# Gate and up products of six feed-forwards with both parts of the activations in one matmul, and a double norm fed from x

## The diff under test

`hT_hi` and `hT_lo` become two halves of one buffer, so that one matmul of an upper weight block meets both (2 x 256 = 512 columns), with the hi x hi sum in a bank's first half and the hi x lo sum in its second. The lower weight block meets `hT_hi` alone, in the first half. Each of the four blocks of a group has a bank of its own, and the next group uses the same four. ScalarE copies the second halves to SBUF, VectorE adds the first halves. In the first group of a stage the order of the blocks is new. At the seam x itself is turned, with the product of both norms' weights as a column on 128 partitions, and the product of x and the final weights is made on GpSimd. Five of the six feed-forwards split their second weight tile in two halves, with waits for each half; f4 turns x ahead of the split, as f2 did.

```diff
-        hT_hi = sb("hT_hi", [P, KC, S], F32R)
-        hT_lo = sb("hT_lo", [P, KC, S], F32R)
+        hT = sb("hT", [P, 2, KC, S], F32R)
+        hT_hi, hT_lo = hT[:, 0], hT[:, 1]
...
-        TURNS_FIRST = ("sb", "sw", "f2")
+        TURNS_FIRST = ("sb", "sw", "f2", "f4")
+        HALVED = (0, 1, 2, 4, 5)
...
-             "f2": Turned("hf2", final_x, lambda c: [(final_y, c // 4)], AFTER_DOWN, gains_at=G_NORM2, cols=cols),
+             "f2": Turned("hf2", x, x_ready("f1"), BETWEEN_FFS, gains_at=G_FINAL, cols=cols),
...
 # TensorE, gate(k, g, part)
                 if first:
-                    places = [(j, q) for q in sorted(range(4), key=lambda q: t_.order.index(4 * part + q)) for j in range(4)]
+                    qs = sorted(range(4), key=lambda q: t_.order.index(4 * part + q))
+                    places = [(j, q) for some in ((qs[:2], qs[2:]) if part == 0 else (qs,)) for js in ((0, 1), (2, 3)) for q in some for j in js]
...
-                    b = (2 * g + j // 2) % 4
-                    start = j % 2 == 0 and cc == (t_.order[0] if first else 0)
-                    stop = j % 2 == 1 and cc == KC - 1
+                    start, stop = cc == (t_.order[0] if first else 0), cc == KC - 1
...
-                    last = passes(ps[:, b, S * (j % 2):S * (j % 2) + S], hi[:, q, s], lo[:, q, s],
-                                  hT_hi[:, cc, :], hT_lo[:, cc, :], start, stop)
+                    if not start:
+                        e.matmul(ps[:, j, 0:S], lo[:, q, s], hT_hi[:, cc, :], start=False, stop=False, skip_group_check=True)
+                    last = e.matmul(ps[:, j, :].rearrange("p (a s) -> p a s", a=2), hi[:, q, s], hT[:, :, cc, :], start=start, stop=stop,
+                                    skip_group_check=True)
+                    if start:
+                        last = e.matmul(ps[:, j, 0:S], lo[:, q, s], hT_hi[:, cc, :], start=False, stop=False, skip_group_check=True)
...
-                        bank_free[b] = (gated, (k, g)) if j // 2 else (gate_scaled, (k, g))
-                    if g == 1 and part == 0 and at == 7:
+                        bank_free[j] = (up_summed, (k, g)) if j // 2 else (gate_summed, (k, g))
+                    if g == 1 and part == 0 and at == (15 if k == 2 else 7):
                         row_sums(t_)
...
 # ScalarE
+            def gate_copy(k, g):
+                w.wait_ge(product, (f"f{k}", g, 0))
...
+                e.activation(acts[:, g % 2, :].rearrange("p (c s) -> p c s", c=2), ps[:, 0:2, S:2 * S], ACT.Copy
+                             ).then_inc(*gate_copied.inc((k, g)))
+            def up_copy(k, g):
...
+                e.activation(acts[:, 2 + g % 2, :].rearrange("p (c s) -> p c s", c=2), ps[:, 2:4, S:2 * S], ACT.Copy
+                             ).then_inc(*up_copied.inc((k, g)))
...
-                split(o_tiles[m][3] + 2)
+                split(o_tiles[m][3] + 2, 0)
+                split(o_tiles[m][3] + 2, 1)
...
 # VectorE
+            def gate_sum(k, g):
+                m = two(acts[:, g % 2, :])
+                w.wait_ge(gate_copied, (k, g))
+                e.tensor_tensor(m, m, ps[:, 0:2, 0:S], ALU.add).then_inc(*gate_summed.inc((k, g)))
...
-                        if k == 2:
+                        if k in HALVED:
+                            split(ups[0][1], 0)
                             turns_rest(t_)
-                            split(ups[0][1])
+                            split(ups[0][1], 1)
...
-                    split(ups[g][1] + 2)
+                    if g:
+                        split(ups[g][1] + 2)
+                    gate_sum(k, g)
                     if g:
                         gate(k, g)
+                    up_sum(k, g)
+                    if g:
                         multiply(k, g)
+                    else:
+                        split(ups[g][1] + 2)
...
 # GpSimd
+            def final_columns():
...
+                e.tensor_tensor(gains[:, G_FINAL:G_FINAL + KC], gains[:, G_FINAL:G_FINAL + KC], gains[:, G_NORM2:G_NORM2 + KC], ALU.mult
+                                ).then_inc(*final_gained.inc("columns"))
+            def times_gains():
+                for n in range(2):
+                    a = slice(512 * n, 512 * n + 512)
+                    w.wait_ge(added, ("f1", n, 1))
+                    for t in range(NT):
+                        last = e.tensor_tensor(final_x[:, t, a], x[:, t, a], final_gain[:, a], ALU.mult)
+                    last.then_inc(*final_y.inc(n))
```

More of the change, by code:

```diff
@@ L44 @@
 TILE = 2048
-G_ATTN, G_FFN, G_NORM2, G_MLAQ, G_MLAKV, NG = 0, 16, 32, 80, 84, 86
+G_ATTN, G_FFN, G_NORM2, G_MLAQ, G_MLAKV, NG, G_FINAL = 0, 16, 32, 80, 84, 86, 88
 C_IDENT, C_NAMASK, C_SWMASK, C_LATER, C_CAUSAL, C_ONES, C_COS, C_SIN, C_FREQ, C_CAP, C_ZERO = (
@@ L229, in program @@
         sb_scored, sb_later, sb_summed = (signal(n) for n in ("p_sb_scored", "p_sb_later", "p_sb_summed"))
-        hi_split, hi_turned, squared, silu_done, ff_hi_done, proj_a, exped, probs_a, lam_exped = (
-            signal(n) for n in ("a_w_hi", "a_hT_hi", "a_squared", "a_silu", "a_ff_hi", "a_proj", "a_exp", "a_probs", "a_lam"))
+        hi_split, hi_turned, squared, gate_copied, up_copied, silu_done, ff_hi_done, proj_a, exped, probs_a, lam_exped = (
+            signal(n) for n in ("a_w_hi", "a_hT_hi", "a_squared", "a_gate", "a_up_half", "a_silu", "a_ff_hi", "a_proj", "a_exp", "a_probs", "a_lam"))
         heads_squared = signal("a_heads_squared")
@@ L235, in program @@
             signal(n) for n in ("a_up", "a_heads", "a_lat_sq", "a_angle", "a_sb_abs", "a_sb_weights", "a_sb_parts"))
-        lo_split, lo_turned, row_done, gate_scaled, gated, ff_lo_done, added, proj_v, topped, probs_v = (
-            signal(n) for n in ("v_w_lo", "v_hT_lo", "v_row", "v_gate", "v_gated", "v_ff_lo", "v_added", "v_proj", "v_top",
+        lo_split, lo_turned, row_done, gate_summed, gate_scaled, up_summed, gated, ff_lo_done, added, proj_v, topped, probs_v = (
+            signal(n) for n in ("v_w_lo", "v_hT_lo", "v_row", "v_gate_sum", "v_gate", "v_up_sum", "v_gated", "v_ff_lo", "v_added", "v_proj", "v_top",
                                 "v_probs"))
@@ L243, in program @@
         lam_done, subln_done, v_angle, normed_v, sb_keep, sb_capped, final_y, final_x_done, neg_sunk, v_rows = (
-            signal(n) for n in ("v_lam", "v_subln", "v_angle", "v_normed", "v_sb_keep", "v_sb_capped", "v_final_y",
+            signal(n) for n in ("v_lam", "v_subln", "v_angle", "v_normed", "v_sb_keep", "v_sb_capped", "g_final_y",
                                 "v_final_x", "v_neg_sinks", "v_rows"))
         scaled, heads_scaled, sunk, rotated_sw = (signal(n) for n in ("g_scaled", "g_heads_scaled", "g_sunk", "g_rotated_sw"))
-        keys_scaled = signal("v_keys_scaled")
+        keys_scaled, final_gained = signal("v_keys_scaled"), signal("g_final_gain")
         halves, rstd, row_diagged, up_scaled, g_na, keys_copied, rotated_g, diff_g, mixed_g = (
@@ L312, in program @@
         AFTER_DOWN = [2, 3, 4, 5, 6, 7, 2, 3]
-        TURNS_FIRST = ("sb", "sw", "f2")
+        BETWEEN_FFS = [2, 3, 4, 5, 6, 7, 4, 5]
+        TURNS_FIRST = ("sb", "sw", "f2", "f4")
+        HALVED = (0, 1, 2, 4, 5)
         def x_ready(stage):
@@ L324, in program @@
              "f1": Turned("hf1", x, x_ready(1), [4, 5, 6, 7], AFTER_OUT, G_FFN + KC, cols),
-             "f2": Turned("hf2", final_x, lambda c: [(final_y, c // 4)], AFTER_DOWN, gains_at=G_NORM2, cols=cols),
+             "f2": Turned("hf2", x, x_ready("f1"), BETWEEN_FFS, gains_at=G_FINAL, cols=cols),
              "f3": Turned("hf3", x, x_ready("sb"), [4, 5, 6, 7], gains_at=G_NORM2 + 2 * KC, cols=cols),
-             "f4": Turned("hf4", x, x_ready("f3"), AFTER_DOWN, gains_at=G_NORM2 + 3 * KC, cols=cols),
+             "f4": Turned("hf4", x, x_ready("f3"), BETWEEN_FFS, gains_at=G_NORM2 + 3 * KC, cols=cols),
              "f5": Turned("hf5", x, x_ready("sw"), [4, 5, 6, 7], gains_at=G_NORM2 + 5 * KC, cols=cols)}
@@ L612, in sync_program @@
                     w.wait_ge(summed, (1, NU - 1))
-                    e.dma_start(final_gain, view_rows(i["final_norm"])).then_inc(*d_rows.inc("final"))
+                    e.dma_start(final_gain, view_rows(i["final_norm"])).then_inc(*d_rows.inc("final_row"))
+                    e.dma_start(gains[:, G_FINAL:G_FINAL + KC], i["final_norm"].rearrange("(c p) -> p c", p=P),
+                                allow_slow_non_contiguous=True).then_inc(*d_rows.inc("final"))
                 if n == ff_tiles[1][0][4][0] + 3:
@@ L672, in wait_split @@
             def wait_split(n, k):
-                w.wait_ge(lo_split, (0, k) if n == 0 else n)
+                halved = (n, 0) in lo_split.value and k < plan[n][0] // 2
+                w.wait_ge(lo_split, (0, k) if n == 0 else (n, 0) if halved else n)
             def keep_busy(n):
@@ L745, in gate @@
                     cc = 4 * part + q
-                    if first and cc == t_.order[2] and j == 0:
+                    if first and part == 0 and at == 8:
```

(94 more changed lines are left out.)

## The computation

```python
def swiglu(h, w_gate_up, w_down):
    gate, up = jnp.split(h @ w_gate_up, 2, axis=-1)
    return (jax.nn.silu(gate) * up) @ w_down
...
        x = x + (jax.nn.silu(h @ w_gate[l]) * (h @ w_up[l])) @ w_down[l]
    return rms_norm(x, final_norm)        # first stack ends here
...
        x = x + 0.5 * swiglu(rms_norm_2(x, norm_gains[i, 0]), ffn_w_gate_up[i, 0], ffn_w_down[i, 0])
```

## Baseline

| | |
|---|---|
| median of three runs | 1621.57 us |
| the profiled execution, its span | 1619.63 us, 1617.8 us |
| PE (TensorE matmul) busy | 1595.2 us, 99% |
| PEld (weight load) busy | 1455.6 us, 90% |
| DVE (VectorE) busy | 941.0 us, 58% |
| ACT (ScalarE) busy | 772.0 us, 48% |
| POOL (GpSimd) busy | 152.5 us, 9% |
| chain of work that ended last | PE 89%, ACT 4%, DVE 3%, POOL 2% |
| TensorE's granted clock | nine tenths or more in all 40 slices, mean 1.0 |

### Profiler output for the unedited kernel

One profiled execution on the slowest core, in us unless ns is written; L12 is line 12 of the kernel. 1 busy time (PEld: TensorE's weight loads), 2 busy tenths in 40 slices (PEclk: granted clock), 3 DMA queues, 4 the chain that ended last, 5 costly groups with the idle time before them and its releaser, 6 DMA issues.

```text
span 1617.8 us, 25821 instructions
## 1 busy us (share of the span) xinstructions
PE 1595.2 (99%) x11133; PEld 1455.6 (90%) x11133; DVE 941.0 (58%) x1147; ACT 772.0 (48%) x999; POOL 152.5 (9%) x193
## 2 busy tenths in 40 slices
PE   8999999999999999999999999999999999999998
PEld 7989999988899998899988889999999998689998
DVE  5866555567665555655556755555655557765554
ACT  5655444355553443544356764344544436654442
POOL 2241000022310000200000000000100004510000
PEclk9999999999999999999999999999999999999999
DMA  9534555643266565555545445555555553356562
GB/s 306 150 105 157 187 190 185 193 157 113 97 198 197 179 192 159 183 182 183 183 154 182 134 131 182 182 182 186 180 183 183 184 181 131 101 168 196 179 191 79
DMA packets 205661, 274.34 MB, mean 170 GB/s; under 512 B 13941, under 2 KB 172747, under 8 KB 205547
## 3 DMA queue, kind: packets, MB, share of 16 engines
q1 hardware_dynamic: 205406, 272.64, 52.4%
q10 hardware_dynamic: 140, 0.04, 0.0%
HBM read 271.53 MB, written 1.13 MB: 169 GB/s over the span
## 4 chain that ended last, share of the span: by engine, by line
PE 89%; ACT 4%; DVE 3%; POOL 2%; issue 1%; DMA 0%; SPq 0%; ACTq 0%; DVEq 0%
PE ps L658 27%; PE ps L659 27%; PE ps L660 27%; PE ps L849 1%; PE ps L859 1%; DVE w_lo L1562 1%; ACT junk L1218 1%; PE ps L879 1%; ACT hT_hi L1209 1%; ACT w_hi L1200 1%; ACT work L1478 1%; DVE w_lo L1566 1%; DVE work L2086 0%; DMA work<-in_t_table 0%; PE ps L873 0%
## 5 line engine op out<-in xcount | busy, mean ns | idle before, releaser
L1566 DVE TENSOR_TENSOR w_lo<-raw,w_hi 128x2048 fp32r<-128x2048 f32 (+1 forms) x203 | 466.9, 2301 | 432.4 <-ACT w_hi L1200 432.0
L658 PE MATMUL ps<-hT_hi,w_hi 128*128 128x256 f32 x2432 | 693.8, 285 | 2.4 <-DVE w_lo L1562 1.0
L659 PE MATMUL ps<-hT_lo,w_hi 128*128 128x256 f32 x2432 | 687.7, 283 | 0.0
L660 PE MATMUL ps<-hT_hi,w_lo 128*128 128x256 f32 x2432 | 687.7, 283 | 0.0
L1200 ACT ACTIVATE w_hi<-raw 128x2048 fp32r<-128x2048 f32 (+1 forms) x203 | 387.4, 1909 | 398.1 <-PE ps L660 397.1
L658 PEld LDWEIGHTS ps<-hT_hi,w_hi 128*128 128x128 f32 x2432 | 465.4, 191 | 8.7 <-issue 2.4
L659 PEld LDWEIGHTS ps<-hT_lo,w_hi 128*128 128x128 f32 x2432 | 465.6, 191 | 3.3 <-issue 0.5
L660 PEld LDWEIGHTS ps<-hT_hi,w_lo 128*128 128x128 f32 x2432 | 465.6, 191 | 0.0
L658 PE MATMUL ps<-w_hi,ffT 128*128 128x512 f32 x576 | 229.1, 398 | 0.0
L659 PE MATMUL ps<-w_lo,ffT 128*128 128x512 f32 x576 | 227.5, 395 | 0.0
L660 PE MATMUL ps<-w_hi,ffT 128*128 128x512 f32 x576 | 227.4, 395 | 0.0
(11 more groups left out here) (204 smaller groups left out, 1271.6 us busy)
## 6 DMA issues: line engine op xcount, KB each, us to landing
raw<-in_ffn_w_gate_up SPq DMA_DIRECT2D x176, 512.0 KB, 4.8
raw<-in_ffn_w_down SPq DMA_DIRECT2D x44, 1024.0 KB, 4.9
raw<-in_w_gate SPq DMA_DIRECT2D x44, 512.0 KB, 4.0
raw<-in_w_up SPq DMA_DIRECT2D x44, 512.0 KB, 5.1
raw<-in_w_down SPq DMA_DIRECT2D x22, 1024.0 KB, 4.9
raw<-in_w_in SPq DMA_DIRECT2D x18, 1024.0 KB, 5.8
raw<-in_sb_w_in SPq DMA_DIRECT2D x12, 1024.0 KB, 5.2
raw<-in_w_o SPq DMA_DIRECT2D x16, 512.0 KB, 4.3
```

Source lines behind the costliest of these rows:

```text
L658: e.matmul(o, a_hi, b_hi, start=start, stop=False)
L659: e.matmul(o, a_hi, b_lo, start=False, stop=False)
L660: return e.matmul(o, a_lo, b_hi, start=False, stop=stop)
L1566: e.tensor_tensor(lo, r, hi.bitcast(F32), ALU.subtract).then_inc(*lo_split.inc(n))
```

## On the chip

Change in run time: -1.2%.

The changed kernel takes 1600.93 us (median of four runs, 1599.28 to 1603.52) against 1621.72 us for the kernel before beside it. The ratio is 0.9875 with a 95% interval of 0.9863 to 0.9886. The forecast was 1607 us; the median lies 0.07 us under the range's low end of 1601, well within the spread of its own runs.

What follows compares the result with a forecast made beforehand. The prediction took TensorE to bound the kernel, with columns setting the pace: 1621.6 - 13.7 (merge) + 3 (first groups) - 3 (waits at the double norm and split halves) = 1607.9 us, taken as 1607, range 1601 to 1615.

Steps and rivals of the forecast that it cites:

- the seam: At the double norm and around the split halves: waits of 0.8, about 2 of 2.7, and 0.9 us go, some 3 us net.
- the merge: In gate and up, 2112 triples of 256s (0.360 us) become a 512 and a 256 (0.3535 us), removing about 13.7 us.
- the loss at first groups: After each first group no down matmuls cover the wait for banks: perhaps 0.5 us lost each, 3 us in all.
- What bounds the kernel: TensorE, busy 1595.2 of 1617.8 us; columns set the pace, weight loads are hidden, a 512 costs 0.0065 us less than two 256s.
- The added work: ScalarE copies and VectorE sums for gate and up in 66 groups: 0.63 and 0.69 us, some 87 us per engine, off the path.
- The slower product on GpSimd: At the double norm: what it gives back is taken off the waits that can go, leaving some 3 us gained.
- the third wait: TensorE's wait for the row factors at the double norm: about 2 of its 2.7 us can go.
- The way to slower: Sums queue behind a 2.3 us VectorE split, freeing banks late: 0.5 us in 60 groups, 30 us, time 1638; slower: 0.06.

## Looking back

### Why the prediction was nearly right, and what it missed

The main cause of the 1.25% is the merge. In the 66 groups of the feed-forwards, TensorE issues one matmul of 512 columns where it issued two of 256, and a group takes 16.87 us instead of 17.11. That is 15.8 of the 20.3 us between the two spans. With the two matmuls of 256 put back and everything else left, the group took 17.11 us again and the kernel 1614.27 us. Another 4.2 us came from the seam between the stacks, where three waits of TensorE went. The forecast of 1607 us had both causes; three terms of its sum (1607.9 us) were off, all to the same side: the loss at first groups by some 3 us, the merge by 2.1 and the seam by about 1.2.

- **What bounds the kernel: right.** The forecast said that columns set TensorE's pace, that weight loads are hidden, and that only a small cost beside the columns is saved per merged matmul. With the lower weights widened to 512 columns at the same number of matmuls and loads, the kernel took 1812.94 us: loads and counts are not the limit. Whether the small cost that a merge saves is the matmul's or its weight load's, which goes with it, no run separates. A reader who took a third fewer matmuls for a third less time in this part would have been wrong by far.
- **The merge's size: mechanism right, term a little small.** The forecast priced the three products of a weight block at 0.360 us before and 0.3535 after, by the spacing of the 512-column matmuls in `down` (0.234 us) and of 256-column ones (0.120), and so 13.7 us. Its rows carry these 0.0065 us per merge only roughly (4.44 us / 19 and 4.43 us / 37 make 0.0058 and 12.2 us in all), since their starts are rounded to 0.01 us; the whole tiles of the kernel before, 5.60 us / 24 and 11.51 us / 96, do give 0.0065. Measured: 0.352 us per pair, 0.0075 us less per block (0.24 / 32), and 15.8 us. The missing 2.1 us are that a pair in gate and up takes 0.001 us less than a 512 of `down` and a 256 together; why stays open. The Trainium skill, in "TensorE: Matmul & The Clock Gate", section "Back-to-back issue gap", gives an isolated matmul's gap a fixed part of 2.5 ns beside its columns; that would make an estimate of 2112 x 2.5 ns = 5.3 us. These matmuls come in a stream, which that section tells apart from an isolated one: here 0.0075 us is saved per merge, and the measurement decides.
- **The added work: right.** Copies and sums were put at 0.63 and 0.69 us each and off the path; they took about 0.59 and 0.68, and TensorE waited 0.2 us for the sums in the whole run. (Of the 87 us that were put on either engine, VectorE's busy time shows 87 and ScalarE's 66.)
- **The loss at first groups: wrong.** The forecast took 3 us off the gain because no `down` lies between a feed-forward's first and second group, so that TensorE would wait there for the sums that free the banks. Its waits for new sums add up to 0.2 us: gate's blocks end half a tile (8 pairs, 2.8 us) ahead of up's, and gate's copy and sum, 1.3 us together, fit into that time. Of the 7.0 us between the forecast's sum and the measured time this term is the largest part; the merge (2.1 us) and the seam (about 1.2 us) are the next.
- **The seam: waits rightly listed, one cause not seen.** The forecast took some 3 us from three waits of 0.8, 0.9 and about 2 of 2.7 us; the seam gave 4.2 us. The first wait was for the product of x and the final norm's weights ahead of the turns: with the product back on VectorE the 0.8 us wait was back, and the seam 1.2 us longer. The second was for the split of the second tile: with whole splits a wait of 1.0 us was back, and the seam 0.9 us longer. The third, 2.1 us for the row factors, was the largest, and the forecast named nothing that would shorten it. The later place of the row sums was not it: with the row sums at the old place TensorE did not wait either (1600.19 us). GpSimd was slowed by VectorE. In the kernel before, GpSimd's power took 2.79 us and its row factors 2.64 us while VectorE split tiles. The kernel before with one wait added, which holds VectorE back until they are done, was 2.7 us faster (1618.50 against 1621.16 us), with 0.69 and 0.73 us for the two and a seam that was 2.3 us shorter. The three parts, 1.2, 0.9 and 2.3 us, make 4.4 us where the seam gave 4.2. In the kernel after, no wait was added; by its timelines the order does the same. The sums of the first group stand ahead of the next split on VectorE, they wait for ScalarE, and GpSimd does its chain in the gap. No run of the changed kernel put that split ahead of the sums, so this last step is read from the trace alone. That this wait went as forecast was luck, since nothing that the forecast named shortened it. The timelines of POOL and DVE after:

```profile
650.67 0.69 POOL L2197 TENSOR_TENSOR small<-small 128x2 f32<-128x2 f32 x1
...
651.74 0.73 POOL L2226 TENSOR_SCALAR row_diag<-const,small 128x128 f32<-128x128 f32 x2
```

```profile
649.90 0.68 DVE L1686 TENSOR_TENSOR work<-work,ps 128x512 f32<-128x512 f32 x1
652.12 0.69 DVE L1699 TENSOR_TENSOR work<-work,ps 128x512 f32<-128x512 f32 x1 [1.54 <-ACT work L1303]
652.72 2.29 DVE L1606 TENSOR_TENSOR w_lo<-raw,w_hi 128x2048 fp32r<-128x2048 f32 x1
```

The slower product on GpSimd cost nothing, where the forecast took some of the gain off for it: with it on VectorE the time was 1600.37 us, the same within the spread, and by the trace the seam was 1.2 us longer.

The Trainium skill, "SBUF — State Buffer", section "Who interferes with whom", says that a VectorE instruction with two SBUF inputs contends with a GpSimd instruction that reads SBUF, and that what they share is an exclusive lock, with issue order deciding who blocks. The traces agree in their numbers: in the kernel before, the two long GpSimd rows end 0.56 and 0.60 us after the split ahead of them. Had the forecast held these two rows against VectorE's at the same microseconds, it could have seen that the third wait depends on VectorE's order.

- **The way to slower, with sums that free the banks late: did not happen.** If the sums queued behind a 2.3 us split on VectorE, the forecast said, 0.5 us would be lost in 60 groups, and the time would be 1638 us. The groups run at TensorE's own pace, 16.87 us each.

### What to carry to other kernels

When TensorE runs back to back, price a merge by the distance between starts and not by durations or by the number of matmuls: here a third fewer matmuls in gate and up made these stretches 2% shorter (0.352 against 0.360 us for a block). Where GpSimd holds a short chain on the critical path, look at what VectorE does in the same microseconds; a wait that keeps a VectorE operation with two inputs in SBUF out of it can make the kernel faster, as one did here by 2.7 us. Gains of 1 us at single places are to be read from the waits of the trace, since times that spread over 1.3 to 4.5 us do not show them.

### What the runs showed of the hardware that was not expected

GpSimd holds up VectorE as well. At the end of the first feed-forward after the change, GpSimd begins to add a mask at 314.66 us, and VectorE's subtraction, else 0.69 us, takes 3.21 us. Timelines of POOL, DVE and PE in the kernel after:

```profile
314.66 3.63 POOL L2253 TENSOR_TENSOR arena<-arena,const 128x1536 f32<-128x1536 f32 x1 [167.08 <-DMA arena<-na_scratch]
```

```profile
315.63 3.21 DVE L1708 TENSOR_TENSOR ffT<-work,ffT 128x512 fp32r<-128x512 f32 x1 [0.70 <-ACT ffT L1315]
```

```profile
318.99 0.48 PE L663 MATMUL ps<-w_hi,ffT 128*128 128x512 f32 x1 [1.08 <-DVE ffT L1708]
```

TensorE loses 1.1 us there. In the kernel before, the mask fell on a split (4.86 us from 318.33 us), and no wait of TensorE is listed there. The subtraction ends 0.55 us after the mask, and so it does in the runs with the two 256s back, the product back on VectorE, whole splits and early row sums, where it takes 3.22, 3.59, 3.39 and 3.21 us. With the lower weights widened the mask fell elsewhere: a sum with one input in PSUM took 0.69 us in the midst of it, and the product behind it, with both inputs in SBUF, 1.89 us, again until 0.55 us after the mask's end. No run was made to move the mask on purpose.

The spacing of 512-column matmuls is not one number. It was 0.233 us in `down`, 0.227 us where only such matmuls of gate and up followed one another, and a pair of 512 and 256 took 0.353 us, more than 0.227 + 0.120 = 0.347. What makes this difference stays open; an order with fewer changes between the two widths was not tried.
